# The output projection and the FFN's norm as one stage over two token blocks, with the first block's norm beside the second block's products

### What does this kernel compute?

```python
def run_layer(x, cvec, l, cache):
    mods = jax.nn.silu(cvec) @ w_ada[l] + b_ada[l]
    sh1, sc1, g1, sh2, sc2, g2 = jnp.split(mods[:, None, :], 6, axis=-1)
    h = _rms(x, norm_w[l, 0]) * (1.0 + sc1) + sh1
    y, new = mixer(h, cache, *mixer_weights[l])      # ends with concat(...) @ w_out
    x = x + g1 * y
    h = _rms(x, norm_w[l, 1]) * (1.0 + sc2) + sh2
    x = x + g2 * _conv_ffn(h, ffn_w_up[l], ffn_conv_w[l], ffn_conv_b[l], ffn_w_down[l])
```

### Which lines change?

One function, `out_norm`, replaces both projections and the norm. The 1152 tokens are taken as two blocks `b`, each with 288 tokens from the first and 288 from the second half of the tokens (`SIDE`, `both`). All 8 weight tiles are loaded, split and multiplied for block 0, then again for block 1: 16 tiles `v_` of 2 x 288 columns. The split operands `y_hi`, `y_lo` and two slots of split weights lie in the memory of `acts`. The squares of a block are piled up on ScalarE and VectorE, and summed over the partitions by one pair of products. The norm's steps are halved: `q` 0 to 3 are block 0's, `q` 4 to 7 block 1's. Block 0's four steps are put behind tiles 10, 11, 13 and 14 (`hosted`) in the programs of ScalarE and VectorE; block 1's follow the last tile. GpSimd takes no part. Layer 0's turns by TensorE are put among the first tile's products; layer 1's weights are no longer loaded during the scans. `x_t` is stored for the FFN in two parts (`spill`), on the queue that also loads the weights.

```diff
@@ -368,131 +368,338 @@
-def norm_quarters(nc, tag, l, which, x_t, x_to, ones, eps, mods, gains, acts, ahead):
...
+SIDE = HALF // 2
+OUT_TILES = 2 * KT
+Y_PIECES = 2 * KT
+W_PIECES = 2 * Y_PIECES
+N_STEPS = 2 * KH
+
+def out_norm(nc, tag, l, d, x_t, y_tok, ident, x_from, x_to, ones, eps, mods, gains, acts, ahead):
+
+    by_token = y_tok is not None
+    quads = [(k, i, min(3, NT - i)) for k in range(KT) for i in range(0, NT, 3)]
+    turn_banks = (4, 5, 6, 7)
+    n_turn = len(turn_banks)
+    per_k = NB if by_token else 1
     with Scope(nc, tag) as s:
+        v = s.sb("v", [P, 4, HALF])
+        w_raw, w_arrived = s.sb("w_raw", [P, 2, KT * P]), [s.sem("w_arrived0"), s.sem("w_arrived1")]
+        sq, inv = s.sb("sq", [P, 2, HALF]), s.sb("inv", [P, 2, HALF])
+        diff = s.sb("diff", [P, 4, SIDE])
+        ps = s.banks(8)
+        turned, y_hi_done, y_lo_done = s.sem("turned"), s.sem("y_hi_done"), s.sem("y_lo_done")
+        w_hi_done, w_lo_done, mm, x_added = s.sem("w_hi_done"), s.sem("w_lo_done"), s.sem("mm"), s.sem("x_added")
+        x_in, spilled = [s.sem(f"x_in{k}") for k in range(KT)], s.sem("spilled")
+        squared, piled, summed = s.sem("squared"), s.sem("piled"), s.sem("summed")
+        logged, inverted, scaled, shifted = s.sem("logged"), s.sem("inverted"), s.sem("scaled"), s.sem("shifted")
+        diffed, hi_done, lo_done = s.sem("diffed"), s.sem("hi_done"), s.sem("lo_done")
+
+        def piece(j):
+            return acts[:, j // (2 * KH), j // KH % 2, j % KH, :]
+
+        def y_of(low, k, a, b):
+
+            first = Y_PIECES * low + 2 * k
+            whole = acts[:, first // (2 * KH), first // KH % 2, first % KH:first % KH + 2, :]
+            return whole.rearrange("p a n -> p (a n)")[:, a:b]
+
+        def w_slot(v_, low):
+            j = W_PIECES + 2 * KH * (v_ % 2) + KH * low
+            return acts[:, j // (2 * KH), j // KH % 2, :, SIDE:SIDE + 2 * P]
+
+        def w_cols(v_, low, k):
+            return w_slot(v_, low)[:, k // 2, k % 2 * P:(k % 2 + 1) * P]
+
+        def w_source(v_):
+            return w_raw[:, v_ % 2, :].rearrange("p (a n) -> p a n", a=KH)
+
+        def both(ap, b):
+
+            return ap.rearrange("p (a n) -> p a n", a=2)[:, :, b * SIDE:(b + 1) * SIDE]
+
+        def two(ap):
+            return ap.rearrange("p (a n) -> p a n", a=2)
+
+        def product(v_, side):
+            return ps[2 * (v_ % 3) + side][:, 0:SIDE]
+
+        def parts(b):
+
+            return ((0, 0, CTX, 0), (0, CTX, SIDE, 1), (1, 0, SIDE, 1)) if b == 0 else ((0, 0, SIDE, 1), (1, 0, SIDE, 1))
+
+        def n_shifts(q):
+            return 4 * min(q, KH) + 2 * max(0, q - KH)
+
+        def h(q, half):
+            return v[:, 2 * (q % 2) + half, :]
+
+        def plain(q, i):
+            return {Q11: h(q, 0)[:, 0:SIDE], Q21: h(q, 1)[:, 0:SIDE], Q22: h(q, 1)[:, SIDE:HALF]}[i]
+
+        def home(q, i, low):
+            b, m = divmod(q, KH)
+            return acts[:, i, low, m, b * SIDE:(b + 1) * SIDE]
+
+        hosted = {KT + 2: 0, KT + 3: 1, KT + 5: 2, KT + 6: 3}
 
         with nc.Block() as block:
             @block.sync
             def _(sp):
+                def load_w(v_):
+                    if v_ >= 2:
+                        sp.wait_ge(w_lo_done, v_ - 1)
+                    sp.dma_start(w_raw[:, v_ % 2, :], d["w_out"][l, v_ % KT]).then_inc(w_arrived[v_ % 2], 16)
+
+                def spill(b):
+                    sp.wait_ge(x_added, KT * (b + 1))
+                    for k in range(KT):
+                        sp.dma_start(both(x_to[:, k, :], b), both(x_t[:, k, :], b)).then_inc(spilled, 16)
+
+                for v_ in range(2):
+                    load_w(v_)
+                for k in range(KT):
+                    if by_token:
+                        sp.wait_ge(turned, len(quads) // 2 * (k // (KT // 2) + 1))
+                    else:
+                        sp.wait_ge(y_lo_done, k + 1)
+                    sp.dma_start(x_t[:, k, :], x_from[:, k, :]).then_inc(x_in[k], 16)
+                    if k == 1:
+                        load_w(2)
+                        load_w(3)
                 for buffer, source, arrived in ahead:
                     sp.dma_start(buffer, source).then_inc(arrived, 16)
+                for v_ in range(4, OUT_TILES):
+                    load_w(v_)
+                    if v_ == KT + 3:
+                        spill(0)
+                spill(1)
+                sp.wait_ge(spilled, 16 * 2 * KT)
 
             @block.gpsimd
             def _(pool):
                 Scope.clear_ended(pool)
+
+            @block.scalar
+            def _(act):
+                def split_w(v_):
+                    if v_ >= OUT_TILES:
+                        return
+                    act.wait_ge(w_arrived[v_ % 2], 16 * (v_ // 2 + 1))
+                    if v_ >= 2:
+                        act.wait_ge(mm, 2 * (v_ - 1))
+                    act.activation(w_slot(v_, 0), w_source(v_), ACT.Copy).then_inc(w_hi_done, 1)
+
+                def square(v_):
+                    b, k = divmod(v_, KT)
+                    act.wait_ge(x_added, v_ + 1)
+                    if k >= 3:
+                        act.wait_ge(piled, (KT - 1) * b + k - 2)
+                    elif k >= 1 and b:
+                        act.wait_ge(piled, KT - 1)
+                    out = inv[:, b, :] if k == 0 else sq[:, k % 2, :]
+                    act.activation(two(out), both(x_t[:, k, :], b), ACT.Square).then_inc(squared, 1)
+
+                def root(b):
+                    act.wait_ge(summed, b + 1)
+                    for side in range(2):
+                        act.activation(inv[:, b, side * SIDE:(side + 1) * SIDE], ps[6 + side][:, 0:SIDE], ACT.Ln,
+                                       bias=eps[:, 0:1], scale=1.0 / D).then_inc(logged, 1)
+                    act.wait_ge(logged, 2 * b + 2)
+                    act.activation(inv[:, b, :], inv[:, b, :], ACT.Exp, scale=-0.5).then_inc(inverted, 1)
+
+                def shift(q):
+                    b, m = divmod(q, KH)
                     for half in range(2):
+                        k = m + KH * half
+                        act.wait_ge(scaled, 2 * q + half + 1)
+                        for lo, hi, c in ((0, CTX, 0), (CTX, HALF, 1)) if b == 0 else ((0, HALF, 1),):
+                            act.activation(h(q, half)[:, lo:hi], h(q, half)[:, lo:hi], ACT.Identity,
+                                           bias=mod(mods, l, SH2, k, c), scale=gains[:, l, 1, k, c:c + 1])\
+                                .then_inc(shifted, 1)
+
+                def high_plain(q):
+                    act.wait_ge(shifted, n_shifts(q + 1))
+                    for i in (Q11, Q21, Q22):
+                        if q >= KH:
+                            act.wait_ge(mm, 2 * OUT_TILES)
+                        else:
+                            act.wait_ge(mm, 2 * KT)
+                        act.activation(home(q, i, 0), plain(q, i), ACT.Copy).then_inc(hi_done, 1)
+
+                def high_diff(q):
+                    for n, i in enumerate((T1, T3, T2, T4)):
+                        act.wait_ge(diffed, 4 * q + n + 1)
+                        act.activation(home(q, i, 0), diff[:, n, :], ACT.Copy).then_inc(hi_done, 1)
+
+                split_w(0)
+                if by_token:
+                    split_w(1)
+                    for n, (k, i, m) in enumerate(quads):
+                        act.wait_ge(turned, n + 1)
+                        act.activation(y_of(0, k, i * P, (i + m) * P), ps[turn_banks[n % n_turn]][:, 0:m * P], ACT.Copy)\
+                            .then_inc(y_hi_done, 1)
+                else:
+                    for k in range(KT):
+                        act.activation(y_of(0, k, 0, TOK), x_t[:, k, :], ACT.Copy).then_inc(y_hi_done, 1)
+                        if k == 0:
+                            split_w(1)
+                for v_ in range(OUT_TILES):
+                    split_w(v_ + 2)
+                    square(v_)
+                    if v_ == KT:
+                        root(0)
+                    if v_ in hosted:
+                        q = hosted[v_]
+                        shift(q)
+                        high_plain(q)
+                        high_diff(q)
+                root(1)
+                shift(KH)
+                for q in range(KH, N_STEPS):
+                    high_plain(q)
+                    if q + 1 < N_STEPS:
+                        shift(q + 1)
+                    high_diff(q)
+
+            @block.tensor
+            def _(pe):
+                def turn(k):
+                    for n in range(NB * k, NB * (k + 1)):
+                        _, i, m = quads[n]
+                        if n >= n_turn:
+                            pe.wait_ge(y_lo_done, n - n_turn + 1)
+                        for t in range(m):
+                            last = pe.transpose(ps[turn_banks[n % n_turn]][:, t * P:(t + 1) * P],
```

(214 more changed lines are left out.)

101 lines of the change are left out of this document (removed).

### What does the profiler show before the change?

The page is one execution under the profiler, slowest core; times in us unless marked ns, Lnnn a source line. Parts: engine busy times, 40 slices in busy tenths (PEclk is TensorE's granted clock), DMA queues, the critical chain, the costliest instruction groups (busy, mean ns, idle before and its releaser), DMA issues. The chain is left out here.

```text
span 3543.6 us, 56530 instructions
## 1 busy us (share of the span) xinstructions
PE 3235.2 (91%) x22812; PEld 2961.8 (84%) x22812; DVE 1847.5 (52%) x3051; ACT 1373.3 (39%) x2300; POOL 540.2 (15%) x454
## 2 busy tenths in 40 slices
PE   5999997889399999999889998999984899999998
PEld 3998755669299999999679996877783899999998
DVE  4321275442777777633533102677645677777433
ACT  4353115760533333322426313555524333333322
POOL 0001371000322222000000011111102322220000
PEclk8999998999699999999889998999987899999999
DMA  5124431020222221454544313222121222222643
GB/s 222 40 78 175 163 145 34 2 78 25 90 68 75 75 75 63 161 161 147 212 173 150 135 48 137 91 72 93 44 96 65 75 75 75 75 75 92 201 162 124
DMA packets 139154, 367.64 MB, mean 104 GB/s; under 512 B 22736, under 2 KB 73936, under 8 KB 129552
## 3 DMA queue, kind: packets, MB, share of 16 engines
q1 hardware_dynamic: 130736, 336.90, 27.6%
q0 software_dynamic: 8160, 27.14, 2.1%
HBM read 283.64 MB, written 80.35 MB: 103 GB/s over the span
## 5 line engine op out<-in xcount | busy, mean ns | idle before, releaser
L89 PE MATMUL ffn__pair<-hf__acts,ffn__w_hi 128*128 128x288 f32 x2464 | 727.0, 295 | 110.7 <-DVE ffn__w_lo L825 110.7
L91 PE MATMUL ffn__pair<-hf__acts,ffn__w_hi 128*128 128x288 f32 x2464 | 729.0, 296 | 0.0
L90 PE MATMUL ffn__pair<-hf__acts,ffn__w_lo 128*128 128x288 f32 x2464 | 727.5, 295 | 0.0
L89 PEld LDWEIGHTS ffn__pair<-hf__acts,ffn__w_hi 128*128 128x128 f32 x2464 | 464.1, 188 | 112.0 <-DVE ffn__w_lo L825 112.0
L90 PEld LDWEIGHTS ffn__pair<-hf__acts,ffn__w_lo 128*128 128x128 f32 x2464 | 464.1, 188 | 0.0
L91 PEld LDWEIGHTS ffn__pair<-hf__acts,ffn__w_hi 128*128 128x128 f32 x2464 | 464.1, 188 | 0.0
L89 PE MATMUL ffn__pair<-hf__acts 128*128 128x384 f32 x1056 | 355.5, 337 | 9.9 <-DVE hf__acts L872 9.9
L90 PE MATMUL ffn__pair<-hf__acts 128*128 128x384 f32 x1056 | 355.0, 336 | 0.0
L91 PE MATMUL ffn__pair<-hf__acts 128*128 128x384 f32 x1056 | 355.0, 336 | 0.0
L858 DVE SCALAR_TENSOR_TENSOR all__x_t<-all__x_t 128x127 f32<-128x127 f32 x352 | 271.1, 811 | 29.4 <-ACT all__x_t L727 29.2
L844 DVE TENSOR_TENSOR all__x_t<-ffn__pair,all__x_t 128x576 f32<-128x576 f32 x308 | 228.2, 753 | 92.0 <-PE ffn__pair L91 86.5
(11 more groups left out here) (372 smaller groups left out, 6747.3 us busy)
## 6 DMA issues: line engine op xcount, KB each, us to landing
hf__raw<-w_down SPq DMA_DIRECT2D x100, 512.0 KB, 3.7
ffn_g<-all__x_t SPq DMA_DIRECT2D x44, 576.0 KB, 3.2
ffn__raw_odd<-ffn_g SPq DMA_DIRECT2D x132, 192.0 KB, 3.7
hf__raw<-w_up SPq DMA_DIRECT2D x44, 512.0 KB, 4.7
in__ada_w<-w_ada SPq DMA_DIRECT2D x16, 1024.0 KB, 5.0
n1a__ada_w<-w_ada SPq DMA_DIRECT2D x16, 1024.0 KB, 9.1
hm__raw<-w_t SPq DMA_DIRECT2D x27, 512.0 KB, 4.1
ffn__raw_odd<-w_up SPq DMA_DIRECT2D x22, 512.0 KB, 5.1
```

The costliest lines, as they stand in the source:

```text
L89: pe.matmul(out, w_hi, v_lo, start=first, stop=False)
L90: pe.matmul(out, w_lo, v_hi, start=False, stop=False)
L91: return pe.matmul(out, w_hi, v_hi, start=False, stop=last)
```

### How long did it take before?

| what | before |
|---|---|
| median of 3 executions | 3555.01 us (3540.99 to 3555.79) |
| the profiled execution's own time | 3545.69 us |
| its span in the trace | 3543.6 us |
| TensorE (PE) busy | 3235.2 us, 91% of the span |
| VectorE (DVE) busy | 1847.5 us, 52% |
| ScalarE (ACT) busy | 1373.3 us, 39% |
| GpSimd (POOL) busy | 540.2 us, 15% |

### What was expected?

It took the projection as bound by TensorE, the norm by VectorE. Shorter tails save 56 us; less 6 for stalls and 8 for layer 1, about 42 us: 3511 us predicted, between 3488 and 3537.

### What happened to the run time?

Change in run time: -1.2%.

| what | before | after |
|---|---|---|
| median | 3554.06 us (3540.99 to 3555.79, 4 executions) | 3509.17 us (3502.99 to 3512.39, 4 executions) |
| ratio after to before | | 0.9879, 95% interval 0.9852 to 0.9907 |
| span of the profiled execution | 3543.6 us | 3510.6 us |
| TensorE, VectorE, ScalarE, GpSimd busy | 3235.2, 1847.5, 1373.3, 540.2 us | 3229.8, 1869.0, 1414.8, 500.5 us |

The kernel became 1.2% faster, about 45 us by the medians. TensorE works as long as before; it waits less.

A forecast was written before the change was run, and what follows sets the result against it.

The forecast's parts named there:

- the cause: In both layers, half of the norm, four of eight half-size steps, moves beside the second block's products.
- the tail: From the last product to the FFN's first: 43 us instead of 71, so 28 us saved per layer.
- the forecast's own sum: Over both layers: 56 us saved, less 6 and 8 us, about 42 us.
- The stall: At hosted tiles, VectorE's 10 us against 6.2 us of products stalls TensorE some 3 us per layer.
- About 100 us of products stay: In each layer's output projection, multiplied columns stay the same (768 products of 288 for 576 of 384): about 100 us.
- Layer 1's extra: Layer 1 loses its preloaded weights and a first tile that covered all three blocks: about 8 us.
- The feared way to a slower kernel: First block's 2.4 MB spill delays next weight tiles 24 us per layer: about 3575 us; slower given 0.05.
- a half-size step of 5.8 us: VectorE's norm step at half size takes 5.8 us, against 12.5 us a full step with GpSimd scaling.

### Why the prediction held, point by point

**The main cause.** The forecast was 3511 us, the median 3509.2 us; the direction, the cause and the tail were right, two smaller terms were not. That the two numbers lie within 2 us is in part luck: the forecast's own sum, 42 us off the 3555.0 us measured till then, gives 3513 us, and the kernel before measured anywhere from 3540 to 3576 us. The kernel became 1.2% faster because two parts of the norm that TensorE used to wait for now run on VectorE and ScalarE beside its products. With all of the norm put back behind the products, and the rest of the change kept, the kernel took 3567.0 us, 0.46% more than before (0.12 to 0.80%). With the squares alone beside the products it took 3541.9 us, and with the first block's four norm steps beside the second block's products as well 3509.2 us. In layer 1 the time from the last product to the FFN's first product was 76.7, 61.3 and 42.4 us in these three, and 70.9 us before the change. So of all that the change does (one stage, two blocks, overlap, no GpSimd) the overlap gives all of the gain, by the medians 25.2 us by the squares and 32.7 us by the steps, and the rest costs 19 us by the medians (3567.0 - 3548.4, the 20 executions of the kernel before beside that run), 16 us by the ratio.

**The tail, 43 us forecast.** The time from the last product to the FFN's first measured 42.4 us in both layers. The forecast added VectorE's operations at half their size, at 0.4 us each; they took 0.46 us alone and about 0.37 us from start to start (2653.44, 2653.81, 2654.18 in three differences), and a step took 6.05 us against 5.8 us forecast.

**The stall, 3 us per layer forecast.** TensorE stood idle once for 3.2 us among the products of each layer, for a weight tile that VectorE split late: a tile behind which VectorE also does a norm step of the first block takes it 9.85 us, and TensorE 6.3 us. The forecast had the cause and the size of the wait. The size came without a working, so that it fits is in part luck: of the four such tiles only the first two stand ahead of a weight split, and of the 2 x (9.85 - 6.3) = 7.1 us that VectorE loses over them 3.2 us came through, as two tiles are split ahead. It left out what followed: in layer 1 the granted clock was 0.50 over the next 14 products, which took 3.46 instead of 1.84 us, 1.6 us more.

**"About 100 us of products stay".** Too small a term. At full granted clock products of 384 columns start every 88.20/509 = 0.1733 us. Those of 288 columns start every 0.1333 us in the first block (45.20 us for 339 of them in layer 0, from 799.71 to 844.91) and every 0.1316 us in the second, where three quarters of 0.1733 would be 0.1300 us. So the 768 products take 384 x 0.1333 + 384 x 0.1316 = 101.7 us where 576 took 99.8 us, 1.9 us more per layer. Why the second block's are quicker no run shows.

**Layer 1's extra, 8 us forecast.** The step that was mis-sized most: layer 1's time from the end of the scans to the last product grew by 15.0 us, of which the stall is 3.2, so 11.8 us stand against 8. The trace has nearly all of it. TensorE's wait before its first product, now for weights that are no longer loaded ahead, grew from 8.60 to 12.25 us, 3.7 us; the narrower products are the 1.9 us above, and the half clock behind the stall 1.6 us. The first block's sum over the partitions, put among the products, holds them up by about 1.0 us. The last 3.5 us are the first tile's, whose products follow the split of `y` and run at a granted clock of 0.50 at first: the first 35 took 2580.80 - 2570.89 = 9.9 us, 5.2 us more than at 0.1333 us each, where before the change 11 took 2590.10 - 2586.48 = 3.6 us, 1.7 us more than at 0.1733 us. In layer 0 the same stretch grew by only 3.7 us, as the first tile's products now run between the turns of `y`: the first starts 10.9 us after ScalarE's last work on the stage ahead, before the change 18.6 us after it. Stage by stage, layer 0 gained 28.5 - 3.7 us and layer 1 28.5 - 15.0 us: 38.3 us in all against 42 us forecast; the medians say 44.9 us, or 39.3 us from the 3548.4 us of 20 executions, and the ratio's interval spans 33 to 53 us.

**The feared way to a slower kernel.** It was that the first block's store for the FFN holds up the next weight tiles on their queue, for 24 us at 97 GB/s. While it ran in layer 0, the queues moved up to 396 GB/s, its 288 KB parts landed after a median of 4.1 us, and from 790 to 910 us ScalarE waited for no weight tile: its splits waited for products (44.7 us in all, eleven times). In layer 1 it was the same from 2590 to 2690 us (42.8 us, ten times). The 97 GB/s was the mean of a stretch with little to move, and no measure of what the queue can do. The DMA view of the 12 us around the store, in 40 slices, and then the first row of ScalarE's waits in the longer stretch:

```profile
GB/s 55 0 123 109 218 382 369 287 317 325 350 371 396 381 394 384 384 376 380 369 388 369 373 388 353 388 384 373 338 290 181 321 269 364 341 164 68 55 41 0
```

```profile
ACT hf__acts L492 <- PE out__bank L91: 44.7, 11, 4.6
```

**GpSimd.** The prediction set a half-size step of 5.8 us beside 12.5 us for a full one, as if all four had been that long. Only the first two were; the third and the fourth took 7.7 and 7.6 us. In the kernel before, with GpSimd's scaling given to VectorE and nothing else changed, the time was the same (0.9999, 0.9982 to 1.0015). VectorE's four low parts took 7.62 us beside GpSimd's multiplications and 2.75 us without them. The Trainium skill, "SBUF — State Buffer", section "Who interferes with whom", says that a VectorE instruction with two SBUF inputs contends with a GpSimd instruction that reads SBUF; these low parts have two SBUF inputs, and the trace agrees.

### What carries over to other kernels?

Where two stages alternate between engines, split the tokens, not the stages: what one block leaves for the other engines can stand beside the next block's products. Price it from the tail behind the last product, and add what the splitting itself costs (more and smaller instructions, weights loaded twice, a thinner first tile): here overlap gave 58 us and the rest cost 16 to 19. A hosted step also delays whatever the products need from the same engine, so compare the hosting engine's time per tile with that of the products, and place the hosted tiles so that the lead is not used up. Price a stall with what follows it: here 3.2 us of waiting brought 1.6 us more at half clock.

### What did the runs show of the hardware?

Products that each load their own weights start every 0.1333 us at 288 columns (0.1316 us in the second block) and every 0.1733 us at 384, at full granted clock (2.4 GHz): columns at that clock plus 13.3 ns (11.6 ns in the second block). At the FFN's start, at a granted clock of 0.50 (1.2 GHz), the same 288 columns take 0.24 us, with nothing added. The Trainium skill, "TensorE: Matmul & The Clock Gate", section "Back-to-back issue gap", gives columns over 2.4 GHz plus 2.5 ns for the gap of an isolated product, an estimate of 122.5 and 162.5 ns here. The trace of this stream has 133.3 (131.6 in the second block) and 173.3 ns, and the measurement decides.

A VectorE difference of 288 elements takes 0.46 us alone and one of 576 elements 0.76 us. A half-size norm step costs 6.05 us behind the products against 10.8 us for a full one on VectorE alone, so halving the steps adds 1.3 us to each pair.
